# Gates' mask rows moved off the value buffer, and one more weight buffer lent in the convolution's space

## The diff under test

The mask rows `vrow` get a place of their own behind `wif`. The value buffer `OVER_V[1]` is lent from piece `mlo` + 1 instead of `scc` + 2, and its first lent load waits for the row squares (`sq_row`) instead of `ml_stages`. `stage[1]` moves to a place within the gates' and convolution's rows, and the buffer `OVER_OWN[1]`, which begins 8 KB into the convolution's space, is lent from piece `sbq` to piece `scu` + 3; its first load waits for `m_qk`.

```diff
@@ -349,7 +349,8 @@
     h_own, scb = r("h_own", [P, KT, P]), r("scb", [P, KT, OWN])
-    stage = [None, r("stage1", [P, CH])]
+    stage = [None, at("stage1", [P, CH], F32, rows_at + 16 * SEQ)]
+    r.o += 4 * CH
     y_sc = r("y_sc", [P, KT, OWN])
     sc_z = r("sc_z", [P, KT, OWN + 2])
     assert r.o >= conv_at + 2 * 8192
@@ -367,7 +368,6 @@
-    vrow = at("vrow", [MLH, 2, SEQ], F32, rows_at - 8 * SEQ)
@@ -378,6 +378,7 @@
     wif = r("wif", [P, KT, 8])
+    vrow = r("vrow", [MLH, 2, SEQ])
     d_ml = at("d_ml", [P, TT, MLH * OWN], F32, wif_at)
@@ -465,7 +466,8 @@
             OVER_V[0]: (piece_at["wkT"] + 2, piece_at[LENT_VALUES[0]] + LENT_VALUES[1]),
-            OVER_V[1]: (piece_at["scc"] + 2, piece_at[LENT_VALUES[0]] + LENT_VALUES[1])}
+            OVER_V[1]: (piece_at["mlo"] + 1, piece_at[LENT_VALUES[0]] + LENT_VALUES[1]),
+            OVER_OWN[1]: (piece_at["sbq"], piece_at["scu"] + 3)}
@@ -613,9 +615,12 @@
             if lent and first:
 
-                sp.wait_ge(half_done, e_end)
+                if slot == OVER_OWN[1]:
+                    sp.wait_ge(s("m_qk"), 16)
+                else:
+                    sp.wait_ge(half_done, e_end)
                 if slot == OVER_V[1]:
-                    sp.wait_ge(s("ml_stages"), 1)
+                    sp.wait_ge(s("sq_row"), TT)
```

## The program it belongs to

```python
def second_block(x, ...):
    h = rmsnorm(x, norm_mix_g)
    proj = h @ w_in                       # 1024 x 13320
    (ml_q, ml_k, ml_v, ml_o, ml_i, ml_f,  # mLSTM: query, key, value, out gate, input and forget gates
     sc_b, sc_c, sc_u,                    # short convolution
     sb_q, sb_k, sb_v,                    # stick-breaking attention
     g_ml, g_sc, g_sb) = split(proj)      # gates of the three branches
    y_ml = head_rmsnorm(sigmoid(ml_o) * mlstm(ml_q, ml_k, ml_v, ml_i + b, ml_f + b), ml_norm_g)
    y_sc = sc_b * causal_conv3(sc_c * sc_u, conv_w)
    y_sb = stick_breaking(sb_q, sb_k, sb_v)
    merged = (sigmoid(g_ml) * (y_ml @ w_ml_proj) + sigmoid(g_sc) * (y_sc @ w_sc_proj)
              + sigmoid(g_sb) * (y_sb @ w_sb_proj))
    x = x + merged @ w_out
    x = x + square(relu(rmsnorm(x, norm_mlp_g) @ w_up)) @ w_down
    return rmsnorm(x, norm_final_g)
```

## Baseline

| | before |
|---|---|
| median of 3 runs | 742.17 us (740.97 to 742.93) |
| span of the profiled execution, slowest core (1) | 733.3 us |
| spans of the 8 cores | 718.9 to 733.3 us |
| mean granted clock, cores 0, 1, 4, 5 / cores 2, 3, 6, 7 | 0.978 to 0.980 / 0.993 to 0.996 |
| TensorE busy | 690.2 us (94%) |
| VectorE, ScalarE, GpSimd busy | 339.5, 219.1, 172.0 us |
| core 1, 420 to 430 us: TensorE busy, DMA share | 10.00 us, 0.37 |
| core 1, 430 to 440 us: TensorE busy, DMA share | 10.00 us, 0.24 |
| core 1, 540 to 560 us: TensorE busy, DMA share | 20.00 us, 0.98 |
| core 1, 680 to 700 us: TensorE busy, clock, DMA share | 20.00 us, 0.81, 0.99 |
| core 2, 680 to 700 us: TensorE busy, clock, DMA share | 20.00 us, 1.00, 1.01 |

### Its profile

One profiled execution on the slowest core, in us unless ns is written; L12 is line 12 of the kernel. 1 busy time (PEld: TensorE's weight loads), 2 busy tenths in 40 slices (PEclk: granted clock), 3 DMA queues, 4 the chain that ended last, 5 costly groups with the idle time before them and its releaser, 6 DMA issues.

```text
span 733.3 us, 9536 instructions; the slowest of 8 cores (718.9 to 733.3 us)
## 1 busy us (share of the span) xinstructions
PE 690.2 (94%) x3884; PEld 435.7 (59%) x3884; DVE 339.5 (46%) x680; ACT 219.1 (30%) x402; POOL 172.0 (23%) x86
## 2 busy tenths in 40 slices
PE   0889999999998999999999999999999998999996
PEld 0456667777886776767565556555466666533331
DVE  5876996252787787763236050115100247610000
ACT  3534324323308787840114240111211032301010
POOL 2603621120129992034302022222100000000000
PEclk9999999999999999999999999999999999998887
DMA  8999434222440551069469729998999699999970
GB/s 264 328 296 298 123 113 113 58 58 62 110 114 20 149 135 45 1 174 328 148 170 269 267 73 286 327 269 267 267 326 324 210 310 292 324 333 326 340 267 15
DMA packets 52765, 150.38 MB, mean 205 GB/s; under 512 B 3945, under 2 KB 5481, under 8 KB 52722
## 3 DMA queue, kind: packets, MB, share of 16 engines
q1 hardware_dynamic: 44480, 134.63, 60.3%
q10 hardware_dynamic: 8242, 15.15, 6.5%
HBM read 145.03 MB, written 4.46 MB: 204 GB/s over the span
## 4 chain that ended last, share of the span: by engine, by line
PE 75%; issue 10%; DVE 8%; DMA 3%; ACT 2%; ACTq 0%; SPq 0%; POOL 0%; POOLq 0%; DVEq 0%
PE psum L807 33%; PE psum L1168 11%; PE psum L1055 4%; DMA raw<-in_ada_w 2%; PE psum L1047 2%; DVE steps L2067 2%; PE psum L880 2%; PE psum L1380 2%; PE psum L1111 2%; PE psum L1368 2%; PE psum L1029 2%; PE psum L1407 1%; PE psum L1019 1%; PE psum L1239 1%; PE psum L1182 1%
## 5 line engine op out<-in xcount | busy, mean ns | idle before, releaser
L712 POOL TENSOR_TENSOR rstd<-stat,neg_half 128x1 f32<-128x1 f32 (+5 forms) x17 | 29.3, 1726 | 367.9 <-DVE stat L2122 224.0
L807 PE MATMUL psum<-w_hi,h_hi 128*128 128x512 f32 (+1 forms) x256 | 104.7, 409 | 1.8 <-DVE h_lo L2096 1.8
L807 PE MATMUL psum<-w_hi,h_lo 128*128 128x512 f32 (+1 forms) x256 | 100.0, 391 | 0.0
L807 PE MATMUL psum<-w_lo,h_hi 128*128 128x512 f32 (+1 forms) x256 | 99.9, 390 | 0.0
L701 POOL TENSOR_TENSOR w_lo<-raw,w_hi 128x2048 fp32r<-128x2048 f32 x9 | 42.3, 4703 | 97.6 <-DVE w_hi L1996 97.6
L807 PEld LDWEIGHTS psum<-w_hi,h_hi 128*128 128x128 f32 x256 | 48.1, 188 | 24.6 <-issue 12.5
L807 PEld LDWEIGHTS psum<-w_lo,h_hi 128*128 128x128 f32 x256 | 48.1, 188 | 10.4
L807 PEld LDWEIGHTS psum<-w_hi,h_lo 128*128 128x128 f32 x256 | 48.1, 188 | 10.1 <-issue 1.0
L2067 DVE TENSOR_SCALAR steps<-keys,thr 128x512 bf16<-128x512 f32 x112 | 52.6, 544 | 2.4 <-PE psum L880 2.4
L1978 DVE TENSOR_TENSOR w_lo<-raw,w_hi 128x2048 fp32r<-128x2048 f32 (+1 forms) x13 | 29.2, 2246 | 43.7 <-ACT w_hi L1579 43.6
L727 POOL TENSOR_SCALAR steps<-keys,thr 128x512 bf16<-128x512 f32 x16 | 36.2, 2273 | 49.6 <-PE psum L880 40.6
(11 more groups left out here) (477 smaller groups left out, 1302.5 us busy)
## 6 DMA issues: line engine op xcount, KB each, us to landing
raw<-in_w_in SPq DMA_DIRECT2D x40, 1024.0 KB, 10.5
raw<-in_ada_w SPq DMA_DIRECT2D x12, 1024.0 KB, 15.3
slot_v<-in_w_in SPq DMA_DIRECT2D x6, 1024.0 KB, 11.5
slot_pe<-in_w_in SPq DMA_DIRECT2D x5, 1024.0 KB, 14.0
bias_scratch<-bias_out ACTq DMA_DIRECT2D x16, 256.0 KB, 4.9
raw<-in_w_out SPq DMA_DIRECT2D x4, 1024.0 KB, 7.3
raw<-in_w_up SPq DMA_DIRECT2D x4, 1024.0 KB, 10.9
raw<-in_w_down SPq DMA_DIRECT2D x4, 1024.0 KB, 22.3
```

The costliest lines, as they stand in the source:

```text
L712: pool.tensor_tensor(rstd[:, a:a + n], stat[:, a:a + n], neg_half[:, 0:n], ALU.pow).then_inc(s("rstd_ready"), 1)
L807: last = pe.matmul(out, lhs, rhs, start=(i == 0 and k == 0 and a == 0), stop=(i == c["halves"] - 1 and k == HK - 1 and a == 2))
```

## Measured

New time over old: 1.0146, so slower.

| | before | after |
|---|---|---|
| median, same chip | 742.23 us (740.97 to 742.93) | 752.25 us (750.88 to 754.72) |
| ratio | | 1.0146 (95% interval 1.012 to 1.0173) |
| span of the profiled execution, slowest core | 733.3 us | 751.0 us (its own time: 752.88 us) |
| mean granted clock of the cores, profiled execution | 0.978 to 0.996 | 0.959 to 0.977 |

The change makes the kernel 10.0 us slower (752.25 - 742.23), and the interval of the ratio lies clear above 1.

A forecast was written before the change was run, and what follows sets the result against it. The prediction took TensorE to bound the kernel from about 390 us on, with no wait for a load. With 0 us removed and 0 us added on the path that sets the end, it forecast 742.0 us, range 738.5 to 745.0 us.

The forecast's parts named there:

- The likeliest outcome of the prediction: Whole kernel: about the same time as before, 742.0 us predicted, chance 0.68 (faster 0.18, slower 0.14).
- What bounds the kernel: From about 390 us on: TensorE bounds the kernel, its longest waits 3.0 and 1.5 us, none for a load.
- Zero added to the critical path: Path that sets the end: 0 us removed and 0 us added, because no load released TensorE before.
- that of the forget rows: Small copy issued at 410.25 us, first read 12.1 us later: estimated to take 8 us and still land in time.
- Where the traffic moves: Load queue: up to two or three megabytes move from after 438 us into the quiet stretch before; 17.8 us stall taken.
- one more piece early: Second buffer, in the convolution's space: claimed to take one more piece early.
- the other waits of the load queue: SyncE's waits for TensorE to finish with a buffer, 140.5 us over 43 issues: to grow by what the stall loses.
- My strongest slower way: Forget-row copy queues some 20 us behind loads, ScalarE holds query rows, TensorE stands 5 us: 747 us; slower chance 0.14.
- The clock elsewhere: Last stage, granted clock 0.81 on four cores: a faster end would need it to change; no reason seen.

## Review

### Why the prediction was wrong

The main cause: with more weight loads under way, four small copies that the gates need land 22.7 us after the first was issued instead of 10.8 us (on the slowest core of either trace), and TensorE stands 5.4 to 8.6 us for them, by core. The likeliest outcome of the prediction, a time within 2% of before, did come out (1.5% more), but the slowdown is clear of noise, and the reason for expecting none was wrong.

**What bounds the kernel: held.** I said that TensorE bounds the kernel there and that no load ever released it. In the traces of the first comparison that is true of the weight pieces after the change still: from 340 us on none is waited for. (On other chips TensorE waited up to 2.3 us in all for pieces of the last matrix on some cores.) With both buffers lent, but the loads held until the small copies were in, or the small copies issued early, the kernel took 720.2 and 719.9 us, against 720.3 us of the kernel before, on cores at full clock (a mean granted clock of 0.984 or more). So the expected gain of zero from lending was right.

**Zero added to the critical path: this step failed.** The prediction added 0 us to the path that sets the end. I saw that more weight traffic could hold up a small copy of ScalarE's queue, but costed only one, that of the forget rows (issued at 410.25 us, read 12.1 us later). After the change it is as harmless as before (issued at 425.0 us, read at 437.1 us). The copies that matter are the four that ScalarE issues at about 390 us, the gates' weights among them. I used their landing, 8 us under traffic, as a yardstick for the other copy, and did not ask how much room they had themselves. The trace before showed it: on the slowest core VectorE already waited 1.6 us for them, until 399.35 us (on six of the others it did not wait), and TensorE began the gate rows at 403.73 us, so they had 4.4 us. With five 1 MB pieces instead of two in the 7 us ahead of them they land 22.7 us after the first issue instead of 10.8 us. TensorE then stands 5.4 to 8.6 us before the gate rows, by core. The copy of the gates' weights alone, waited for by itself, took 17.0 to 20.8 us: it is 1024 packets of 32 bytes, and on one core 1178 packets of the weight pieces passed among 1135 of ScalarE's. With the loads held until the copies are in, or the copies issued some 65 us earlier, and all else as in the kernel after, the wait and the loss are both gone.

**Where the traffic moves: wrong place.** I had two or three megabytes of loads move from behind 438 us into the quiet stretch before it, because that is where the 17.8 us wait for the gates stood. That wait was not what mattered: with the value buffer's part of the change alone the kernel measured 0.9989 of the kernel before (0.9952 to 1.0025). It is the buffer in the convolution's space, lent from the first `sbq` piece on, that moves the whole rotation one buffer ahead, so that key and `mlo` pieces go out before the copies instead of behind them. With that buffer alone TensorE waited 4.8 to 8.7 us and cores at full clock took 11.3 us more. I had passed it over as one more piece early. I also read the other waits of the load queue as waits for TensorE alone, to grow by what the stall loses. Those for TensorE's own-row products hardly grew (141.4 against 140.5 us); those for GpSimd's split of the weights grew most, from 51.7 to 78.4 us.

**The size of the slower case: too small.** My strongest slower way named the right kind of event, a small copy stuck behind bulk loads with 5 us of standstill, and 747 us; the copy was another one, and the price larger. On a second chip, cores at full clock took 735.1 us (4 cores) against 722.9 us (34 cores), 12.2 us more. Set against the trace before on one core, the lateness of 11.5 us behind the gate rows is made up of 0.8 us that were there before the copies were issued and are not shown to come from the change, 1.0 us because ScalarE was longer at issuing the copies and its next result came late, 7.5 us in the wait (9.25 - 1.8), and 2.2 us in the gate rows themselves (11.5 - 9.25), which run partly at half clock behind the standstill. It is still there at 577 us. On the chip of the first comparison the median shows 10.0 us, between executions whose clocks differ.

**The clock elsewhere.** I saw no reason for the clock in the last stage to change. Stretches at 0.81 stand in traces of kernels with and without the change, at places that differ by core and execution; the profiled execution with the convolution's buffer alone has none on any core, and its slowest core still took 735.1 us. On the second chip few cores of the kernel after were at full clock (4 of 48, against 34 of 56 of the kernel before), and in all four executions of the first comparison its cores were at 0.957 to 0.977, against 0.978 to 0.996 in the one profiled execution of the kernel before. That is seen but not explained, and how much of the 10.0 us of the median it makes stays open.

### What to carry to other kernels

Before bulk loads are let go earlier, list every small transfer that is issued or in flight in that stretch, on any queue, and read for each how long before its use it lands; the slack of those, and not the wait that the change takes away, sets the price. Look at the rows of such a transfer and not only at its bytes: here 32 KB in 1024 rows took 17.0 to 20.8 us beside full load queues. A slack of 4.4 us was used up by two or three more pieces ahead of it. The cheap cure is to issue constants long before they are read, which gave all of the loss back here; and ahead of a loosened queue, ask first whether anything waits for what it loads, as nothing did here.

### What the hardware showed that I had not expected

- A copy of 32 KB in 1024 rows, issued on ScalarE's queue, took 17.0 to 20.8 us to land with five 1 MB pieces of SyncE's queue issued just ahead of it and three just behind; all four copies together took at most 5.6 us when only two pieces were ahead and the next were held back. Being issued from another queue did not let the small copy pass: on one core the last of the five pieces landed at 409.7 us, the copy at 413.1 us and the first piece issued behind it at 413.2 us. From 398.4 to 412.5 us ScalarE's packets and SyncE's passed about one for one (1135 and 1178).
- The Trainium skill, "DMA: Bandwidth & Descriptors", section "Queues, rings and completion order", says that a completion increment lands only after every earlier write of that DMA engine, across its queues. Here that order can account for no more than some 0.6 us: packets of the small copy still ran at 412.5 us, and it landed at 413.1 us.
- Issuing the four copies took ScalarE 4.8 us beside the fuller queues, instead of 3.0 us, and what ScalarE does next came later by that. What holds the issue up is not shown.
- A standstill of TensorE of 7.4 us cost more than its length: the granted clock behind it was at the lower level for some microseconds (0.61 on average from 410 to 420 us), and the gate rows took 2.2 us more than on the same core before.
